# A three-kind attention layer on eight cores: a stick-breaking unit first, seven key blocks and q|gate accumulated in all eight PSUM banks, the forget columns with the third unit

## The chip, the cores and the metric

The program runs on the 8 NeuronCores of one Trainium2 chip, all with the same instructions, on two dies of four cores each. There is no communication between the cores. The metric is device time of the slowest core in microseconds (us). The time before is the median of three runs.

## The reference

One layer over x of 1024 rows by 1024 columns, in float32:

```python
h = rmsnorm(x, norm_g)
proj = h @ w_in                      # q, k, v, gate of 3 groups x 8 heads of 64, and 8 forget logits
o_sb = stick_breaking_attention(q_sb, k_sb, v_sb)            # weights from cumulated log(1 - sigmoid)
o_ch = chunked_relpos_attention(rms(q_ch), rms(k_ch), v_ch)  # band of 9 chunks of 64, softmax
log_f = log_sigmoid(f_logit + b_forget)                      # needs the 8 forget columns
o_fx = forgetting_attention(rms(q_fx), rms(k_fx), v_fx, log_f)  # softmax(scores + cum_i - cum_j)
mixed = concat(o_sb * silu(g_sb), o_ch * silu(g_ch), o_fx * silu(g_fx))
return x + mixed @ w_out
```

## The kernel before

**The split over cores.** Each core answers for one block of 128 query rows. It gets x rolled so that its own block is the last of eight blocks of 128 rows (OWN = 7), and computes keys and values of all eight blocks itself; queries and gates only of its own block. So nothing crosses between cores, and every core does nearly the same work.

**Products in three parts.** Each matrix is split into a high and a low part of TensorE's 32-bit format: ScalarE (ACT in the rows) writes the high part, VectorE (DVE) or GpSimd (POOL) the low one. A product over one k-tile of 128 is three matmuls: x high with w high, x low with w high, x high with w low. The split of x is L733 (high) and L907 (low), that of the weights L757 (high) and L914 (low).

**Units.** The 24 heads are worked in six units of four heads; UNIT names them as (kind, half). FOX is the forgetting attention, STICK the stick-breaking one, BAND the chunked one. For each unit the steps are: "proj", keys and values of one block (8 k-tiles x 3 matmuls of 512 columns, or in a FOX unit 0 a matmul of 264 columns, keys and forget columns, and one of 256, the values); "qg", queries and gates of the own block, 24 matmuls of 512 columns into PSUM bank 5; "kvev", ACT's copy of a block's keys and values out of PSUM (L776 to L787 where the unit carries forget columns, L782 otherwise); "kturn", transposes of the keys, which ACT (L816, L818) and DVE (L958, L960) copy out; "qev" and "qturn" the same for queries; then for each head scores, weights, their transposes ("pturn") and the product with the values. The heads of a unit run between the projection matmuls of the next one. The output projection with w_o ends the kernel.

**What the forget columns feed.** After all eight blocks of the unit that carries them: two steps "fturn" (eight transposes, L1178, copied to rb at L833), then "softplus" on ACT (an exponential, L838, a table load, a logarithm, L840), a running sum on DVE, a write to DRAM ("decay") and eight loads that spread it over the partitions ("bias").

**Order.** `plan()` gives each step a time out of a table AT and sorts; every engine walks the sorted list and issues its own part of each step in that order. Nothing is reordered later: an engine whose next instruction waits on a semaphore holds all behind it. SyncE (SP) issues all loads in that order too: pieces of x (16, of 256 KB), pieces of weights ("chunk", 256 KB each), and the eight blocks of x rows (512 KB each) of which ACT sums the squares (L739).

**The start before.** The first unit is (FOX, 0). FIRST = 4 blocks are accumulated side by side while the first halves of x and the keys' and values' weights arrive, k-tile by k-tile. The second halves of x and the unit's q|gate weights come after that; the other four blocks and q|gate follow, into banks that the first four have left.

Of the kernel before, what the change touches and what calls it, by code (L numbers as in the profile page):

```python
# [80 lines left out]
AT = {"p0": 0.755, "pk": 0.393, "kv1": 3.851, "kv1b": 0.158, "wom": 0.123, "womk": 0.358, "bl": 0.13, "vl": 0.349,  # L81
      "vlk": 0.026, "wor": 0.64, "work": 0.194, "wolo": -0.175, "wolo_m": -0.442, "wolo_r": 0.414, "rw0": 3.714,
      "xk": 0.233, "x1": 2.355, "x1k": 0.239, "rs0": 3.39, "rs1": 3.581, "rs2": 4.649, "rs3": 5.269, "n0": 2.9,
      "nk": 0.117, "n1": 4.096, "n1k": 0.332, "nl": 1.674, "nlk": 0.06, "lead": 0.923, "lead0": 1.413, "k1": 4.21,
      "kvev": 1.285, "knorm": 0.012, "kturn_stick": 0.325, "kturn": 0.032, "qg": 1.207, "qgw": 2.653, "kvw": 1.421,
      "qg0": 4.922, "qg0k": 0.369, "qev": -1.332, "qturn": -0.464, "fturn": 0.132, "decay": 0.317,
      "decay_sum": 0.002, "first": 0.807, "first_0": 1.328, "span": 1.75, "span_0": 1.466, "span_3": 1.095,
      "span_4": 0.845, "lag": 0.889, "half": 0.866, "values": 0.349, "recip": 0.962, "weigh": 0.46, "vsplit": 0.358,
      "gfin": -0.517, "gturn": 0.693, "gather": 0.249, "mixhi": 0.333, "first_5": 0.924, "span_5": 0.365,
      "lag_5": 0.482, "wox": 0.684, "woxk": 0.6, "wo0": -0.06, "wo": 0.137, "wo_late": 3.604, "wo_last": 4.134,  # L90
# [19 lines left out]
def plan():  # L110
# [21 lines left out]
    for j in range(NB // 2):  # L132
        at(AT[f"rs{j}"], "rs", j)
# [1160 lines left out]
```

## Time and profile before

| | |
|---|---|
| median of 3 runs | 416.96 us (416.52 to 417.53) |
| profiled execution, own time | 416.38 us |
| its span on the slowest core (core 1) | 414.6 us |
| spans of the eight cores | 410.4 to 414.6 us |
| median of cores 0 to 3, of cores 4 to 7 | 413.9 us, 413.8 us |

The span runs from a core's first to its last instruction; 1.8 us of the execution's own time lie around it. Rows of the profile below count from the start of the span and are of core 1 where nothing else is said. PE is TensorE's matmuls, PEld its weight loads, which run beside them.

### The profile page before, as it was taken

How to read it: one execution, taken by the hardware profiler on the slowest of the kernel's cores; microseconds unless marked ns; L12 is line 12 of the kernel's file. 1: busy time of each engine (PE TensorE's matmuls, PEld its weight loads, DVE VectorE, ACT ScalarE, POOL GpSimd, SP SyncE). 2: the span in 40 equal slices, each digit the busy share in tenths (PEclk: the TensorE clock that was granted, in tenths of full speed). 3: DMA queues.
4: the chain of work that ended last, by engine and by line, in shares of the span. 5: the costliest groups of instructions: out<-in, count | busy, mean ns of one | idle time of the engine just before them, and what ended most of it. 6: DMA issues, size and time to landing. Idle time of an engine off the chain costs nothing.

```text
span 414.6 us, 5922 instructions; the slowest of 8 cores (410.4 to 414.6 us)
## 1 busy us (share of the span) xinstructions
PE 378.2 (91%) x1980; PEld 312.0 (75%) x1980; DVE 260.1 (63%) x505; ACT 261.5 (63%) x508; POOL 132.2 (32%) x158
## 2 busy tenths in 40 slices
PE   5993889879999999999999999999999889985984
PEld 3993889758888877888887778877888668773772
DVE  2733454973555586666484485597658767676874
ACT  3647776974554676566393655587557866685861
POOL 2003652500001022112133236246223347386370
PEclk9987799999999999999999999999999999999999
DMA  7978373314216280111144010034337525649221
GB/s 167 262 248 262 132 212 97 101 35 146 79 26 228 52 214 23 28 43 28 51 136 119 27 51 25 28 102 127 103 126 211 177 77 140 164 127 248 103 78 51
DMA packets 23773, 48.20 MB, mean 116 GB/s; under 512 B 2864, under 2 KB 2864, under 8 KB 23744
## 3 DMA queue, kind: packets, MB, share of 16 engines
q1 hardware_dynamic: 23504, 47.82, 39.2%
q8 instruction: 16, 0.26, 0.2%
q14 instruction: 13, 0.11, 0.1%
q0 software_dynamic: 96, 0.01, 0.1%
q10 hardware_dynamic: 144, 0.00, 0.0%
HBM read 47.26 MB, written 0.56 MB: 115 GB/s over the span
## 4 chain that ended last, share of the span: by engine, by line
PE 59%; DVE 11%; ACT 11%; issue 7%; DMA 7%; POOL 4%; SPq 0%; ACTq 0%; DVEq 0%; POOLq 0%
PE ps L1136 32%; PE ps L1153 6%; PE ps L1192 5%; PE ps L1201 4%; PE ps L1214 4%; DMA rb<-xn 3%; PE ps L1130 2%; PE ps L1232 2%; PE ps L1134 2%; DMA wraw<-w_kv 2%; PE ps L1164 2%; DMA rawkv<-xT 2%; POOL z L706 2%; DVE kst L960 1%; ACT wkv L757 1%
## 5 line engine op out<-in xcount | busy, mean ns | idle before, releaser
L1136 PE MATMUL ps<-wkv,xs 128*128 128x512 f32 x816 | 213.8, 401 | 0.0
L1136 PEld LDWEIGHTS ps<-wkv,xs 128*128 128x128 f32 x816 | 148.5, 189 | 30.0
L1130 PE MATMUL ps<-wkv,xs 128*128 128x264 f32 x192 | 53.1, 311 | 9.7 <-ACT sq L787 6.6
L1134 PE MATMUL ps<-wkv,xs 128*128 128x256 f32 x192 | 52.0, 302 | 0.0
L1130 PEld LDWEIGHTS ps<-wkv,xs 128*128 128x128 f32 x192 | 40.7, 212 | 11.8 <-ACT sq L787 6.8
L671 POOL TENSOR_TENSOR kmr<-kms,mhalf 128x4 f32<-128x4 f32 x26 | 30.8, 1183 | 56.0 <-DVE kms L930 55.5
L1153 PE MATMUL ps<-wqg,xs 128*128 128x512 f32 x144 | 42.3, 402 | 2.3 <-DVE gate L946 1.4
L914 DVE TENSOR_TENSOR wqg<-wraw,wqg 128x512 fp32r<-128x512 f32 x48 | 37.0, 772 | 9.0 <-ACT wqg L757 8.5
L757 ACT ACTIVATE wkv<-wraw 128x512 fp32r<-128x512 f32 (+1 forms) x66 | 39.9, 631 | 2.9 <-PE ps L1136 1.4
L1134 PEld LDWEIGHTS ps<-wkv,xs 128*128 128x128 f32 x192 | 40.9, 213 | 0.3
L914 DVE TENSOR_TENSOR wkv<-wraw,wkv 128x512 fp32r<-128x512 f32 (+1 forms) x52 | 36.7, 731 | 5.0 <-ACT wkv L757 4.8
L867 ACT ACTIVATE pt<-ps 128x512 fp32r<-128x512 f32 (+1 forms) x44 | 24.1, 555 | 23.5 <-PE ps L1201 23.2
L818 ACT ACTIVATE kst<-ps,gain 64x256 fp32r<-64x256 f32 x52 | 24.5, 470 | 21.9 <-PE ps L1164 21.4
L1039 DVE TENSOR_TENSOR pt<-ps,pt 128x512 fp32r<-128x512 f32 (+1 forms) x44 | 27.5, 635 | 16.6 <-ACT pt L867 15.8
L960 DVE SCALAR_TENSOR_TENSOR kst<-ps,gain,kst 64x256 fp32r<-64x256 f32 x52 | 25.1, 483 | 17.3 <-ACT kst L818 16.6
L857 ACT ACTIVATE z<-z,small 128x1024 f32<-128x1024 f32 (+1 forms) x12 | 12.6, 1047 | 31.6 <-DVE small L1015 31.6
L706 POOL TENSOR_TENSOR z<-z,rb 128x1024 f32<-128x1024 f32 x8 | 17.5, 2182 | 44.4 <-DVE rb L1032 44.4
L757 ACT ACTIVATE wqg<-wraw 128x512 fp32r<-128x512 f32 x48 | 30.1, 631 | 2.0 <-PE ps L1153 1.6
L1153 PEld LDWEIGHTS ps<-wqg,xs 128*128 128x128 f32 x144 | 25.3, 189 | 7.0 <-issue 1.6
L782 ACT ACTIVATE rawkv<-ps,rsv 128x512 f32<-128x512 f32 x34 | 23.4, 689 | 9.7 <-PE ps L1136 9.3
L1192 PE MATMUL ps<-kst,qst 128*128 128x512 f32 (+1 forms) x96 | 26.2, 396 | 3.6 <-DVE kst L960 3.5
L1214 PE MATMUL ps<-pt,vst 128*128 128x256 f32 x148 | 24.5, 287 | 0.0
(126 smaller groups left out, 531.1 us busy)
## 6 DMA issues: line engine op xcount, KB each, us to landing
wraw<-w_qg SPq DMA_DIRECT2D x48, 256.0 KB, 5.0
wraw<-w_kv SPq DMA_DIRECT2D x40, 256.0 KB, 2.8
wraw<-w_o SPq DMA_DIRECT2D x24, 256.0 KB, 3.7
rawkv<-xT SPq DMA_DIRECT2D x16, 256.0 KB, 6.5
rb<-decay_scratch SPq DMA_DIRECT2D x8, 512.0 KB, 5.2
wraw<-w_kv SPq DMA_DIRECT2D x8, 260.0 KB, 7.1
z<-xn SPq DMA_DIRECT2D x4, 512.0 KB, 5.0
rb<-xn SPq DMA_DIRECT2D x4, 512.0 KB, 5.2
```

Source lines behind the costliest of these rows:

```text
L671: nc.gpsimd.tensor_tensor(kmr[:, i % 4, :], kms[:, :], mhalf[:, 0:HU], ALU.pow).then_inc(s_kmr, 1)
L706: nc.gpsimd.tensor_tensor(z[:, :], z[:, :], rb[:, 1:SEQ + 1], ALU.mult).then_inc(s_w, 1)
L757: nc.scalar.activation(hi, shaped(chunk_raw(c), hi), ACT.Copy).then_inc(s_whi, 1)
L914: nc.vector.tensor_tensor(lo, shaped(chunk_raw(c), lo), hi.bitcast(F32), ALU.subtract).then_inc(s_wlo, 1)
L960: ins = nc.vector.scalar_tensor_tensor(out=dst, in0=src, scalar=gain_of(u, 1)[rows, :], in1=hi, op0=ALU.mult, op1=ALU.subtract)
L1039: nc.vector.tensor_tensor(turned(n, h)[:, :, 1, :], psT(m)[:, 0:cnt * P].rearrange("p (b q) -> p b q", q=P), turned(n, h)[:, :, 0, :].bitc ...
L1130: nc.tensor.matmul(ps[:, at, 0:UW + HG], xk, wkv[:, k, w, 0:UW + HG], **flags)
L1134: ins = nc.tensor.matmul(kv_banks(u, b)[:, 1, :], xk, wkv[:, k, w, UW + HG:KVW], **flags)
L1136: ins = nc.tensor.matmul(ps[:, at, :], xk, wkv[:, k, w, 0:2 * UW], **flags)
L1153: ins = nc.tensor.matmul(psQ, xs[:, x, k, OWN * P:SEQ], wqg[:, k % 2, w, :], start=(k == 0 and q == 0), stop=(k == KT - 1 and q == 2))
L1192: ins = nc.tensor.matmul(psS[:, (h + 1) * HALF - wh:(h + 1) * HALF], qst[:, part, i, :], kst[:, place, at:at + wh], start=(part == 0), sto ...
L1214: ins = nc.tensor.matmul(psO[:, i * UW:(i + 1) * UW].rearrange("p (v q) -> p v q", q=P), split_v(n)[:, b - bl[0], :], w, start=(b == bl[0] ...
```

## The change

The units are put in another order: (STICK, 0), (STICK, 1), (FOX, 0), (FOX, 1), (BAND, 0), (BAND, 1). The unit with the forget columns is FU = 2, the third. Seven blocks (FIRST = 7) and q|gate of the first unit are accumulated side by side in all eight banks: for each k-tile 21 matmuls of keys and values and 3 of q|gate. Block 7 follows in bank 0, once block 2 has left it. Both halves of x and both kinds of weights are loaded interleaved: for each k the second half of x, the q|gate piece, the first half of x, the key and value piece. In the third unit the keys go with the forget columns (264 wide) into bank 0 or 1, and the values in a step of their own, "projv", 256 wide, into bank 5, after the block before has been evacuated; its q|gate goes into one of banks 0 and 1, after all its blocks. Two start times move (1.5 blocks after unit 0, 1 after unit 2), the mask of the forget rows has a load step of its own, and the numbers of AT are others throughout.

```diff
-UNIT = [(FOX, 0), (STICK, 0), (STICK, 1), (FOX, 1), (BAND, 0), (BAND, 1)]
+UNIT = [(STICK, 0), (STICK, 1), (FOX, 0), (FOX, 1), (BAND, 0), (BAND, 1)]
+FU = 2
-FIRST = 4
+FIRST = 7
+BANK0 = (6, 7, 0, 1, 2, 3, 4, 0)
...
+AT = {"p0": 0.412, "kv1": 0.013, "kv1b": 0.135, "wom": 0.115, "womk": 0.724, "bl": 0.403, "vl": 0.339, "vlk": 0.045,
...
     for k in range(KT):
-        at(xk * k, "x", k, 0)
-        at(xk * k + 0.01, "chunk", "kv", 0, k)
+        t = k * AT["xk"]
+        for h in range(2):
+            at(t + h * AT["x1"], "x", k, h)
+            at(t + h * AT["x1"] + 0.01, "chunk", *(("qg", 0, k) if h else ("kv", 0, k)))
         for b in range(FIRST):
-            at(AT["p0"] + AT["pk"] * k, "proj", 0, b, k)
-        at(AT["x1"] + AT["x1k"] * k, "x", k, 1)
+            at(AT["p0"] + k, "proj", 0, b, k)
+        at(AT["p0"] + k + 0.01, "qg", 0, k)
...
+                    if u == FU and b != bl[-1]:
+                        at(t + k / KT / 2, "proj", u, b, k)
+                        at(t + 0.5 + k / KT / 2, "projv", u, b, k)
+                    else:
+                        at(t + k / KT, "proj", u, b, k)
+                        if u == FU:
+                            at(t + 0.13 + k / KT, "projv", u, b, k)
...
+                        if u == 1 and b == 0:
+                            pe.wait_ge(s_kvev, BANK0.index(at) + 1)
+                        elif u == FU + 1 and b == 0:
+                            pe.wait_ge(s_kvev, g)
+                        elif u:
+                            pe.wait_ge(s_kvev, g - 1)
+                        if u == FU + 1 and b == 1:
+                            pe.wait_ge(s_qev, FU + 1)
+                            pe.wait_ge(s_gev, FU + 1)
...
+                        w0 = UW + HG if u == FU else 2 * UW
+                        ins = nc.tensor.matmul(ps[:, at, 0:w0], xk, wkv[:, k, w, 0:w0], **flags)
...
+                if kind == "projv":
+                    _, u, b, k = step
+                    if k == 0 and b == 0:
+                        pe.wait_ge(s_qev, u)
+                        pe.wait_ge(s_gev, u)
+                    elif k == 0:
+                        pe.wait_ge(s_kvev, EVAC["kvev", u, b])
+                    for q, (x, w) in enumerate(((0, 0), (1, 0), (0, 1))):
+                        ins = nc.tensor.matmul(ps[:, 5, 0:UW], xs[:, x, k, b * P:(b + 1) * P], wkv[:, k, w, UW + HG:KVW],
+                                               start=(k == 0 and q == 0), stop=(k == KT - 1 and q == 2))
...
                 if kind == "qg":
                     _, u, k = step
...
+                    if k == 0 and u == FU:
+                        pe.wait_ge(s_kvev, EVAC["kvev", u, OWN - 1] + 1)
```

TensorE's program at its very start, before: each row is a line, an operation and its output and operands; wkv and xs are the split weights and the split x.

```order
L1097 MATMUL ps<-gate 128x512 x2
L1130 MATMUL ps<-wkv,xs 128x264
L1134 MATMUL ps<-wkv,xs 128x256
L1130 MATMUL ps<-wkv,xs 128x264
L1134 MATMUL ps<-wkv,xs 128x256
L1130 MATMUL ps<-wkv,xs 128x264
```

The same place now; line 1153 is "proj", 1186 "qg", 1197 "kturn".

```order
L1115 MATMUL ps<-gate 128x512 x2
L1153 MATMUL ps<-wkv,xs 128x512 x21
L1186 MATMUL ps<-wqg,xs 128x512 x3
L1153 MATMUL ps<-wkv,xs 128x512 x21
L1186 MATMUL ps<-wqg,xs 128x512 x3
```

The pairs of 264 and 256 columns have become matmuls of 512, and q|gate, which stood behind the second four blocks, goes along with each k-tile; the pair of rows stands eight times.

ScalarE's program where the unit with the forget columns ends, before (L776 to L787 evacuate its last block, L833 is fturn, L838 and L840 softplus):

```order
L776 ACTIVATE fraw<-ps,rs 128x8
L779 ACTIVATE rawkv<-ps,rsv 128x256
L780 ACTIVATE rawkv<-ps,rsv 128x256
L787 ACTIVATE sq<-ps,rs8 128x256
L757 ACTIVATE wkv<-wraw 128x512
L833 ACTIVATE rb<-ps,bf 8x512 x2
L838 ACTIVATE rb<-rb 8x1024
L840 ACT_TABLE_LOAD
L840 ACTIVATE rb<-rb 8x1024
L827 ACTIVATE qst<-ps,gain 128x512
L757 ACTIVATE wqg<-wraw 128x512
```

And now (L793 to L804 the evacuation, L772 weight splits, L851 fturn, L856 and L858 softplus); the two splits in the last row but one and the ones ahead are of this unit's own q|gate weights, k-tiles 2 to 7:

```order
L793 ACTIVATE fraw<-ps,rs 128x8
L796 ACTIVATE rawkv<-ps,rsv 128x256
L797 ACTIVATE rawkv<-ps,rsv 128x256
L804 ACTIVATE sq<-ps,rs8 128x256
L772 ACTIVATE wqg<-wraw 128x512
L835 ACTIVATE kst<-ps,gain 64x2x128 x2
L772 ACTIVATE wqg<-wraw 128x512 x2
L851 ACTIVATE rb<-ps,bf 8x512 x2
L772 ACTIVATE wqg<-wraw 128x512
L856 ACT_TABLE_LOAD
L856 ACTIVATE rb<-rb 8x1024
L858 ACT_TABLE_LOAD
L858 ACTIVATE rb<-rb 8x1024
L772 ACTIVATE wqg<-wraw 128x512 x2
```

The splits of six of the eight q|gate k-tiles stand behind the last block's evacuation, and the last two of them behind both table loads, the exponential and the logarithm.

TensorE's program at that place now (L1167 is projv, L1211 fturn, L1204 qturn, L1225 the first scores of the unit):

```order
L1167 MATMUL ps<-wkv,xs 128x256 x3
L1186 MATMUL ps<-wqg,xs 128x512 x3
L1197 MATMUL ps<-ident,rawkv 128x128 x2
L1186 MATMUL ps<-wqg,xs 128x512 x6
L1211 MATMUL ps<-ident,fraw 8x128 x8
L1186 MATMUL ps<-wqg,xs 128x512 x15
L1153 MATMUL ps<-wkv,xs 128x512 x3
```

Before, blocks of the next unit (L1136) stood between these steps; now q|gate of the same unit stands there alone, and the next unit's projection begins after it.

## Rows read from the trace of the kernel before

**Rows 1.** The page, part 1: busy time of each engine.
```profile
PE 378.2 (91%) x1980; PEld 312.0 (75%) x1980; DVE 260.1 (63%) x505; ACT 261.5 (63%) x508; POOL 132.2 (32%) x158
```

**Rows 2.** Stretches, core 1: length, busy PE, PEld, DVE, ACT, POOL, clock, DMA, GB/s.
```profile
8.30:13.40 5.10, 5.08 (x23) 5.10 (x24) 3.97 (x6) 3.94 (x6) 0.00 (x0) 1.00 1.10 307
...
18.70:30.80 12.10, 12.10 (x93) 12.10 (x93) 4.93 (x8) 5.57 (x10) 0.00 (x0) 0.81 0.78 239
...
35.10:41.80 6.70, 0.07 (x2) 0.03 (x1) 2.74 (x6) 6.55 (x16) 2.48 (x5) 0.66 0.77 254
41.80:47.50 5.70, 5.70 (x26) 5.70 (x27) 1.83 (x5) 3.75 (x9) 3.20 (x5) 0.50 0.62 214
47.50:60.00 12.50, 9.98 (x74) 9.17 (x73) 7.54 (x16) 11.09 (x24) 6.62 (x10) 1.00 0.51 151
...
75.00:92.20 17.20, 13.08 (x73) 10.45 (x71) 15.18 (x24) 14.83 (x25) 4.18 (x5) 0.99 0.22 64
92.20:95.30 3.10, 3.05 (x7) 2.48 (x8) 0.00 (x0) 0.00 (x0) 0.00 (x0) 0.50 0.64 211
95.30:200.00 104.70, 103.89 (x523) 84.95 (x523) 63.08 (x110) 60.79 (x111) 16.19 (x19) 1.00 0.30 84
```

**Rows 3.** Waits of TensorE: its line, what it waited for: us, times, longest.
```profile
PE ps L1130 <- ACT sq L787: 6.6, 1, 6.6
```

**Rows 4.** Timeline of the start, core 1: start, duration, instruction, idle before, releaser.
```profile
8.32 0.56 PE L1130 MATMUL ps<-wkv,xs 128*128 128x264 f32 x1 [3.06 <-ACT wkv L757]
...
10.12 0.64 ACT L757 ACTIVATE wkv<-wraw 128x520 fp32r<-128x520 f32 x1 [0.77 <-DMA wraw<-w_kv]
```

**Rows 5.** Timeline of TensorE: pairs and runs on core 1, the last two on core 0.
```profile
14.04 0.28 PE L1130 MATMUL ps<-wkv,xs 128*128 128x264 f32 x1
...
14.28 0.29 PE L1130 MATMUL ps<-wkv,xs 128*128 128x264 f32 x1
...
96.91 5.81 PE L1136 MATMUL ps<-wkv,xs 128*128 128x512 f32 x24
...
219.29 0.96 PE L1136 MATMUL ps<-wkv,xs 128*128 128x512 f32 x3
220.07 0.96 PE L1153 MATMUL ps<-wqg,xs 128*128 128x512 f32 x3
```

**Rows 6.** Timeline of ScalarE, core 1, two places.
```profile
57.18 1.08 ACT L739 ACTIVATE rb<-rb 128x1024 f32<-128x1024 f32 x1
...
58.22 1.16 ACT L757 ACTIVATE wqg<-wraw 128x512 fp32r<-128x512 f32 x2
...
159.00 0.69 ACT L782 ACTIVATE rawkv<-ps,rsv 128x512 f32<-128x512 f32 x1
159.57 0.32 ACT L892 ACTIVATE mix<-tmp 128x128 fp32r<-128x128 f32 x1
160.34 0.77 ACT L816 ACTIVATE kst<-ps 64x256 fp32r<-64x256 f32 x2 [0.45 <-PE ps L1164]
```

**Rows 7.** Timeline of ScalarE and TensorE around fturn and the first scores, core 1.
```profile
79.52 0.27 ACT L776 ACTIVATE fraw<-ps,rs 128x8 f32<-128x8 f32 x1
80.76 0.65 ACT L757 ACTIVATE wkv<-wraw 128x512 fp32r<-128x512 f32 x1
81.03 1.03 PE L1178 MATMUL ps<-ident,fraw 128*8 128x128 f32 x8 [1.60 <-ACT sq L787]
81.66 1.25 ACT L833 ACTIVATE rb<-ps,bf 8x512 f32<-8x512 f32 x2 [0.26 <-PE ps L1178]
82.95 1.06 ACT L838 ACTIVATE rb<-rb 8x1024 f32<-8x1024 f32 x1
84.03 1.28 ACT L840 ACT_TABLE_LOAD   x1
85.32 1.06 ACT L840 ACTIVATE rb<-rb 8x1024 f32<-8x1024 f32 x1
92.25 2.08 PE L1192 MATMUL ps<-kst,qst 128*128 128x512 f32 x4 [2.56 <-DVE kst L960]
```

More of the change, by code:

```diff
@@ L76, in width @@
     return P * len(blocks(n // HU))
[L81 to L90, printed above, removed]
[17 rows of a table removed]
+AT = {"p0": 0.412, "kv1": 0.013, "kv1b": 0.135, "wom": 0.115, "womk": 0.724, "bl": 0.403, "vl": 0.339, "vlk": 0.045,
+      "wor": 0.591, "work": 0.185, "wolo": -0.441, "wolo_m": -1.34, "wolo_r": 0.177, "rw0": 3.435, "xk": 0.661,
+      "x1": -0.078, "x1k": 0.188, "n0": 1.481, "nk": 1.015, "nl": 0.032, "nlk": 0.872, "lead": 1.308, "k1": 0.202,
+      "kvev": 2.288, "knorm": 0.054, "kturn_stick": 0.222, "kturn": 0.356, "qg": 1.505, "qgw": 2.844, "kvw": 1.604,
+      "qev": -1.45, "qturn": 0.062, "fturn": -0.681, "decay": -0.493, "decay_sum": 0.164, "first": 0.806,
+      "first_2": 1.332, "span": 1.745, "span_2": 1.447, "span_3": 1.096, "span_4": 0.853, "lag": -0.426,
+      "half": 0.746, "values": 0.259, "recip": 1.179, "weigh": 0.426, "vsplit": 1.226, "gfin": -1.293,
+      "gturn": 0.244, "gather": 0.391, "mixhi": 0.511, "first_5": 1.009, "span_5": 0.355, "lag_5": 0.499,
+      "wox": 0.772, "woxk": 0.433, "wo0": -0.098, "wo": 0.145, "wo_late": 4.111, "wo_last": 4.38, "qturn_2": 0.962,
[14 rows of a table added]
+      "kvev_last": 0.533, "kturn_last": 0.832, "knorm_last": 0.127, "knorm_3": -0.034, "qg_1": 0.559,
+      "half_5": 0.039, "kvw_3": 1.096, "gturn_1": 0.591, "weigh_1": -0.01, "weigh_0": -0.013, "knorm_5": 0.056,
+      "rsl": 0.176, "k1b": 0.149, "mask": 0.328, "lead0": 0.48}
@@ L132, in plan @@
     for j in range(NB // 2):
[L133 removed]
+        at(rows[2 * j + 1] + AT["rsl"], "rs", j)
     for b in range(FIRST):
[L135 to L137 removed]
+        at(KT + AT["kv1"] + AT["kv1b"] * b, "kvev", 0, b)
+        at(KT + AT["k1"] + AT["k1b"] * b, "kturn", 0, b)
     start = [0.0]
     for u in range(1, NU + 1):
[L140 removed]
+        start.append(start[-1] + len(blocks(u - 1)) + (1.5 if u == 1 else 1 if u - 1 == FU else 0))
     for u in range(NU):
@@ L174, in plan @@
                 else:
-                    at((s - 0.3 if u == 0 else s - 0.9) if i == 0 else s - when("span", u) + 0.06, "bias", n)
+                    at((s - 0.3 if u == FU else s - 0.9) if i == 0 else s - when("span", u) + 0.06, "bias", n)
                 at(s + when("recip", u), "recip", n)
@@ L188, in plan @@
                 at(g + when("mixhi", u), "mixhi", n // 2)
-    at(start[1] + AT["fturn"], "fturn", 0)
-    at(start[1] + AT["fturn"] + 0.05, "fturn", 1)
-    at(start[1] + AT["decay"], "softplus")
-    at(start[1] + AT["decay"] + AT["decay_sum"], "decay")
+    t = start[FU + 1]
+    at(t - 1 + AT["mask"], "mask")
+    at(t + AT["fturn"], "fturn", 0)
+    at(t + AT["fturn"] + 0.05, "fturn", 1)
+    at(t + AT["decay"], "softplus")
+    at(t + AT["decay"] + AT["decay_sum"], "decay")
     end = start[NU]
@@ L1095, in _ @@
             for bank in (4, 5):
-                nc.tensor.matmul(ps[:, bank, :], gate[:, 0, 0:P], gate[:, :, :].rearrange("p a c -> p (a c)"), start=True, stop=False)
+                nc.tensor.matmul(ps[:, bank, :], gate[:, 0, 0:P], gate[:, :, :].rearrange("p a c -> p (a c)"), start=True, stop=True)
             pe.wait_ge(s_const, 3)
```

123 lines of the change are left out of this document (59 added, 64 removed), and 31 rows, old and new, of the table AT.

## The prediction, as put on record before the changed kernel ran

> **What bounds the kernel now.** I read the page first: TensorE is busy 91% of the span [rows 1], no other engine above 63%. So the time is TensorE's work plus the places where it stands still or runs at a lower clock. The stretches of core 1 [rows 2] show where these are: nearly all in the first 95 us. From 95.3 on it is busy 103.89 of 104.70 us at full clock. Before that the reader is to see three losses. From 35.1 to 41.8 it does nothing, 6.7 us; the list of waits names the cause, the evacuation of the fourth block [rows 3]: the first four blocks are done, and ACT works through row squares, splits of x and copies ahead of the banks that the next matmuls want. Behind that gap the granted clock is 0.50 (1.2 GHz) for 5.7 us. From 47.5 to 60.0 it is busy 9.98 of 12.50. The profiled execution took 416.38 us with a span of 414.6, the median is 416.96; I make the sum against the span 414.6 and carry the difference in us over to the median.
>
> **The start.** The first real matmul ran at 8.32, when the first pieces of x and of keys' and values' weights were there and split [rows 4]. Now these two are the third and the fourth load, behind x's other half and the q|gate piece. The second weight piece before was also the fourth load; its split began at 10.12 and took 0.64 [rows 4]. So the first matmul comes at 10.8, 2.5 us later.
>
> The opening then holds 8 k-tiles x 24 = 192 matmuls 512 wide. At full clock one costs (5.81 - 0.40)/23 = 0.235 us, where 0.40 is what the last one drains [rows 5]. The first 5.1 us before ran 23 narrow matmuls at 0.22 each [rows 2], against 0.12 later (two starts 0.24 apart for a pair, [rows 5]): the array ran at half speed there, though that row's clock says 1.00. I take 12 wide matmuls in the same 5.1 us, and 180 x 0.235 = 42.3. The stretch at 0.81 (12.1 us, [rows 2]) comes again, as every core is as dense here; a wide matmul there costs (220.07 - 219.29)/3 = 0.26 [rows 5], so 12 to 15 us lose 1.2 to 1.4: I take 1.3. The opening ends at 10.8 + 5.1 + 42.3 + 1.3 = 59.5. A k-tile is 24 x 0.235 = 5.6 us of TensorE, for which ACT has four splits and some of a row square, 4 x 0.52 + 1.04 = 3.1 (the second of two splits in a row adds 1.16 - 0.64 = 0.52, [rows 4, 6]), so neither ACT nor DVE is late. The loads needed until about 50 us are 32 pieces of 0.26 MB and four blocks of rows of 0.52, 10.5 MB or some 225 GB/s from 3 us on; the trace shows 239 to 307 while it loads hard [rows 2]. So TensorE is the limit, and the gap of 6.7, the 2.5 of the third loss and the half clock behind them are gone.
>
> **From the opening to the first scores.** Eight full banks then leave at once. TensorE has 48 wide matmuls (block 7, and one block of the next unit), 8 pairs of key transposes and the query's, about 48 x 0.235 + 1.4 = 12.7 us. ACT has, by [rows 6]: eight evacuations at 159.57 - 159.00 = 0.57, eight key copies of 0.67 (0.77 less what drains under the next), nine weight splits at 0.52, one row square 58.22 - 57.18 = 1.04, and three copies for query and gate, about 1.3; then DVE's last half, 0.5, and at the start the last matmul's 0.4. That is 4.6 + 5.4 + 4.7 + 1.0 + 1.3 + 0.5 + 0.4 = 17.9 us. ACT sets it, TensorE idles some 5 of the 18 us, in pieces, and the first scores come at 59.5 + 17.9 = 77.4. Before they came at 92.25 [rows 7].
>
> **The rest.** What followed the first scores before is 414.6 - 92.25 = 322.35 us. To it:
> - the 3.1 us at clock 0.50 right behind 92.2 [rows 2] came of a pause of 2.56 [rows 7]; it goes: -1.5
> - before had run 252 wide matmuls or pairs by its first scores, the changed one 240: 12 x 0.235 = +2.8
> - the 192 narrow pairs now lie here, 0.24 a pair for 0.235: +1.0; eight fturn transposes, 1.03 less a drain: +0.8
> - the third unit's end, worked out below: +6.4, and the half clock behind it, by the stretch behind 92.2: +1.4
> - its last block is interleaved, so projv starts three narrow matmuls (0.36 us) after the keys' and waits for the whole evacuation of block 6, 1.24 us [rows 7], with its start: +0.8
> - ACT gets 4.7 us of softplus in a stretch where it is over half busy; I allow +0.6 for what is late behind it (between 0 and 1.5).
>
> **The third unit's end.** Since all blocks and then q|gate stand in a row on TensorE, and there are only two q|gate buffers, TensorE has nothing but q|gate to do and needs each split. ACT stands between: after the last values' matmul it has the evacuation, 80.76 - 79.52 = 1.24 (and 0.2 to begin), the split of k-tile 2, the keys' copies, two more splits, the fturn copies, the split of k-tile 5, then table load, exponential, table load and logarithm, and only then the split of k-tile 6. With [rows 7] for what isn't above: 0.2 + 1.24 + 0.58 + 0.67 + 1.16 + 1.15 + 0.58 + (1.29 + 1.08 + 1.29 + 1.08 = 4.7) + 0.58 = 10.9, and 0.7 for DVE's low half: 11.6 us. TensorE has six k-tiles at 0.7, two transposes and fturn in that time, 4.2 + 0.2 + 0.8 = 5.2. It idles 6.4 us, some 4 of them in one piece ahead of k-tile 6. Before, the same softplus [rows 7] stood beside projection blocks whose weights were split ahead, and cost only fturn's 1.6. The bounds: 1.6, if something fills in, and 11.6 - 4.2 = 7.4.
> ACT's program order decides this: the two late splits aren't held by data but by what stands ahead of them. The Trainium skill says the same of the hardware, in "TensorE: Matmul & The Clock Gate", the section on the array's architectural detail: the queues of ScalarE and VectorE are strictly first in, first out. By a freer queue the sum would be 3 to 4 us less.
>
> **The sum.** 77.4 + 322.35 - 1.5 + 2.8 + 1.0 + 0.8 + 6.4 + 1.4 + 0.8 + 0.6 = 412.0, against 414.6: 2.6 us less. On the median: 416.96 - 2.6 = **414.3 us**. So the start gives about 15 us earlier scores, of which 3 are work put off, and the third unit takes back some 9.
>
> **Rivals.**
> - *The clock falls in the handover behind the opening* (slower). TensorE would be busy 12.7 of 17.9 us in small pieces. At half clock its 48 matmuls cost 20.5 and with the turns about 22.5 us, more than ACT's 17.9: TensorE becomes the limit and the first scores come 4.6 later, 416.6 or 419.0 on the median. It decides as soon as the handover costs 2.6 more. For it: a pause of 2.56 was enough for 0.50 at 92.2 [rows 2, 7]. Against it: 47.5 to 60.0 and 75.0 to 92.2, busy 80% and 76%, ran at 1.00 and 0.99.
> - *The clock of 0.81 stays through the opening.* 180 matmuls at 0.26 in place of 0.235 cost 4.5, of which 1.3 are in the sum: +3.2, so 417.5. For it: it came 10 us after the start of work and lasted 12.1 us. Against it: it ended at 30.8 with TensorE still busy, and 95.3 to 200.0, denser still, shows 1.00 [rows 2]. The Trainium skill is for the rival: "TensorE: Matmul & The Clock Gate", Part 1, has a limiter that takes a die to 13/16 of its clock once three of its cores run dense matmuls, for as long as the load lasts. By that rule the opening costs 3.2 more and the rest too; the trace has the value, not the duration.
> - *Loads or row squares starve the opening.* Were the rate the 214 GB/s of 41.8 to 47.5 [rows 2], 10.5 MB would be there at 52 us, when the last k-tile should start at 54. Just enough; with a burst late, +3: 417.3. Since all rows wait their turn behind ACT's splits, the same holds there.
> - *The third unit's end costs what the first's did*, 1.6 in place of 6.4, and leaves the clock alone: 414.3 - 4.8 - 1.4 = 408.1. For it: the bound above. Against it: ACT's order.
>
> **How the numbers follow.** A measurement of this kernel tells 0.2%, 0.8 us, from no change. Chances: my forecast 0.50, its own range 411.5 to 417.0, 0.39 of it faster by over 0.8, 0.08 within, 0.03 beyond; the clock falling in the handover 0.18, all slower; 0.81 throughout 0.15, of which 0.04 is within and 0.11 slower; starved 0.07, 0.02 within and 0.05 slower; the cheap end 0.10, all faster. Faster 0.49, same 0.14, slower 0.37. The range takes in the forecast's and the three slower cases and leaves the cheap end out: 410.8 to 420.3.
>
> **What would show it.** TensorE's first real matmul at 10.8, no gap over 1 us until about 59.5, and one stretch of 0.81 of 12 to 15 us in it; ACT without a pause from there to the first scores at about 77, with TensorE idle some 5 us in small waits on evacuations and key copies, the clock at 1.00; in the third unit's end waits of TensorE on q|gate splits of 6.4 in all, the longest of about 4 behind the logarithm, and a clock of 0.50 for about 3 us behind it. First scores later than 80, or 0.50 in the handover, means the first rival; an opening over 61 with clock 0.81 in over 20 us of it the second. The prediction is wrong too if later units, whose order the new table also moves, pause more than the 0.8 of 105 us that they do now; I counted nothing for them.

## The result, and the profile after

| | before | after |
|---|---|---|
| median | 416.74 us (415.17 to 427.13, 10 runs) | 418.77 us (417.92 to 432.31, 10 runs) |
| ratio | | 1.0047, interval 1.0033 to 1.0062 |
| span, slowest core; median of the cores | 414.6; 413.9 | 417.3 (core 6); 415.2 |

The change made the kernel slower by 0.47%, some 2 us; 414.3, faster, was forecast. The ratio leaves out the slow executions, such as the changed kernel's two highest, in which the clock of cores 2 and 3 was 0.91 in the mean and that of the others 0.97 to 0.98.

The page of the changed kernel, busy time and the slices for TensorE and its clock, against [rows 1]:

```profile
PE 380.2 (91%) x1980; PEld 311.8 (75%) x1980; DVE 267.6 (64%) x505; ACT 260.8 (62%) x508; POOL 125.0 (30%) x158
...
PE   3999987999999999998579999999999799995995
...
PEclk9799998999999999999969999999999999999799
```

The loss of the start is gone (from the second slice to the nineteenth none is below 7), and there is a new hole at the slices 20 and 21, 198 to 219 us. The stretches of core 6 show the opening and what follows it (columns as in [rows 2]):

```profile
18.00:30.80 12.80, 12.80 (x57) 10.39 (x56) 5.64 (x9) 7.71 (x14) 1.36 (x4) 1.00 0.98 303
30.80:57.60 26.80, 26.80 (x118) 21.63 (x117) 9.94 (x16) 14.53 (x26) 2.75 (x8) 1.00 0.72 202
57.60:76.90 19.30, 15.62 (x69) 11.82 (x68) 14.25 (x28) 18.49 (x38) 2.32 (x7) 0.91 0.56 156
```

From 18.0 to 57.6 TensorE is never idle, with the clock at 1.00; ScalarE is busy 18.49 of the next 19.30 us. TensorE's timeline at the places that answer to [rows 4, 5, 7], start, duration and idle time before:

```profile
10.89 7.21 PE L1153 MATMUL ps<-wkv,xs 128*128 128x512 f32 x21 [5.63 <-ACT wkv L772]
...
57.57 0.60 PE L1197 MATMUL ps<-ident,rawkv 128*128 128x128 f32 x4
59.76 0.44 PE L1197 MATMUL ps<-ident,rawkv 128*128 128x128 f32 x2 [1.59 <-DVE kst L975]
...
76.92 1.08 PE L1225 MATMUL ps<-kst,qst 128*128 128x512 f32 x4
...
116.61 4.35 PE L1153 MATMUL ps<-wkv,xs 128*128 128x512 f32 x18
120.79 0.60 PE L1234 MATMUL ps<-ident,z 128*128 128x128 f32 x4
...
142.21 3.11 PE L1153 MATMUL ps<-wkv,xs 128*128 128x264 f32 x24
145.16 3.00 PE L1167 MATMUL ps<-wkv,xs 128*128 128x256 f32 x24
148.16 0.63 PE L1234 MATMUL ps<-ident,z 128*128 128x128 f32 x4
```

The first real matmul stands at 10.89, the end of the opening at 57.57, the first scores at 76.92. Core 6 is the latest of the eight here: the others have their first real matmul at 9.1 to 10.3 and the end of the opening at 55.2 to 56.8. The third unit's end, the same engine:

```profile
199.80 0.96 PE L1186 MATMUL ps<-wqg,xs 128*128 128x512 f32 x3 [1.06 <-DVE wqg L931]
201.83 0.97 PE L1186 MATMUL ps<-wqg,xs 128*128 128x512 f32 x3 [1.07 <-DVE wqg L931]
202.64 1.04 PE L1211 MATMUL ps<-ident,fraw 128*8 128x128 f32 x8
203.95 1.66 PE L1186 MATMUL ps<-wqg,xs 128*128 128x512 f32 x6 [0.28 <-DVE wqg L931]
206.58 0.96 PE L1186 MATMUL ps<-wqg,xs 128*128 128x512 f32 x3 [0.97 <-DVE wqg L931]
211.62 2.93 PE L1186 MATMUL ps<-wqg,xs 128*128 128x512 f32 x6 [4.08 <-DVE wqg L931]
214.35 1.48 PE L1153 MATMUL ps<-wkv,xs 128*128 128x512 f32 x3
```

Its waits on q|gate splits are 1.06 + 1.07 + 0.28 + 0.97 + 4.08 = 7.5 us, and behind the last of them six matmuls take 2.73 us from start to start, twice the usual 1.4: the clock is at 0.50 (1.2 GHz). In the list of waits over the whole span the same wait is at the head, with one more of 0.8 elsewhere, and ScalarE's timeline shows what the longest one is:

```profile
PE ps L1186 <- DVE wqg L931: 8.2, 6, 4.1
```

```profile
205.61 1.28 ACT L856 ACT_TABLE_LOAD   x1
206.90 1.06 ACT L856 ACTIVATE rb<-rb 8x1024 f32<-8x1024 f32 x1
207.98 1.28 ACT L858 ACT_TABLE_LOAD   x1
209.27 1.05 ACT L858 ACTIVATE rb<-rb 8x1024 f32<-8x1024 f32 x1
210.24 1.13 ACT L772 ACTIVATE wqg<-wraw 128x512 fp32r<-128x512 f32 x2
```

The first scores of each unit make a ruler for all kernels of this study. The numbers are medians over the eight cores, worked out from the timelines (us from the start of the span). The last two columns are stages: each core's own time from its second unit's first scores to its third's, and from there to its fourth's, and then the median.

| kernel | 1st unit | 2nd | 3rd | 4th | 6th | span | 2nd to 3rd | 3rd to 4th |
|---|---|---|---|---|---|---|---|---|
| before | 91.0 | 154.0 | 218.2 | 287.8 | 386.4 | 413.9 | 64.1 | 69.5 |
| changed | 75.9 | 139.1 | 223.7 | 288.9 | 388.6 | 415.2 | 84.5 | 65.2 |
| old_opening | 79.6 | 142.8 | 228.3 | 293.4 | 392.7 | 419.8 | 85.9 | 65.1 |
| old_late_table | 75.7 | 138.9 | 223.5 | 290.8 | 389.6 | 417.0 | 84.5 | 67.1 |
| softplus_late | 75.8 | 139.0 | 225.5 | 290.7 | 390.6 | 417.7 | 86.7 | 65.3 |
| interleaved_end | 75.5 | 138.7 | 226.6 | 292.5 | 392.0 | 418.8 | 87.9 | 65.2 |
| keys_first | 72.3 | 135.6 | 219.7 | 284.9 | 385.1 | 412.1 | 84.4 | 65.1 |
| keys_first_again | 72.5 | 135.8 | 220.2 | 285.5 | 385.9 | 412.5 | 84.4 | 65.0 |
| softplus_behind_q | 72.7 | 135.9 | 218.5 | 285.7 | 385.9 | 412.5 | 82.6 | 66.7 |
| heads_later | 71.6 | 134.9 | 217.8 | 288.5 | 388.1 | 414.8 | 82.6 | 70.5 |
| filled_pause | 72.6 | 135.8 | 219.1 | 284.1 | 383.8 | 410.6 | 83.2 | 65.0 |
| no_tables | 72.8 | 136.0 | 216.5 | 281.6 | 381.1 | 408.0 | 80.5 | 65.0 |
| split_softplus | 72.4 | 135.7 | 218.4 | 283.5 | 383.0 | 410.5 | 82.5 | 65.1 |

The two profiles of keys_first differ by 0.2 to 0.8 us in the columns of first scores and by 0.1 at most in the stages, so small effects are read from the stages below.

The changed kernel is 15.1 us ahead at the first scores and has lost all of it by the fourth unit's: 213.0 us against 196.8. It lies between the second and the third unit's first scores, 84.5 us for 64.1; the stage behind that gives 4.3 back. Part of the 84.5 is only order, since q|gate of the third unit now stands ahead of the next unit's blocks.

### The profile page after: what moved, and what is told of

It reads as the page before. It is cut to its first block, busy times and chain, and to the rows that moved or that the text cites. A ratio compares the mean times of both kernels' runs of the same rounds, so it can differ in the third digit from the quotient of the medians.

```text
span 417.3 us, 5935 instructions; the slowest of 8 cores (414.2 to 417.3 us)
## 1 busy us (share of the span) xinstructions
PE 380.2 (91%) x1980; PEld 311.8 (75%) x1980; DVE 267.6 (64%) x505; ACT 260.8 (62%) x508; POOL 125.0 (30%) x158
## 4 chain that ended last, share of the span: by engine, by line
PE 66%; DVE 14%; ACT 7%; issue 7%; DMA 3%; POOL 1%; SPq 0%; ACTq 0%; DVEq 0%; POOLq 0%
PE ps L1153 40%; PE ps L1186 6%; PE ps L1167 5%; PE ps L1225 4%; PE ps L1247 3%; PE ps L1234 3%; DVE wkv L931 2%; PE ps L1197 2%; PE ps L1265 2%; DMA wraw<-w_kv 2%; DVE kst L977 2%; DVE pt L1057 2%; DVE z L1029 1%; DMA rb<-decay_scratch 1%; ACT pt L884 1%
## 5 line engine op out<-in xcount | busy, mean ns | idle before, releaser
L1153 PE MATMUL ps<-wkv,xs 128*128 128x512 f32 (+1 forms) x1008 | 245.9, 384 | 5.8 <-ACT wkv L772 5.6
L1153 PEld LDWEIGHTS ps<-wkv,xs 128*128 128x128 f32 x1008 | 176.1, 192 | 38.4 <-issue 7.2
L931 DVE TENSOR_TENSOR wqg<-wraw,wqg 128x512 fp32r<-128x512 f32 x48 | 39.1, 819 | 19.8 <-ACT wqg L772 19.3
L772 ACT ACTIVATE wkv<-wraw 128x512 fp32r<-128x512 f32 (+1 forms) x66 | 39.9, 627 | 7.2 <-PE ps L1265 3.3
L686 POOL TENSOR_TENSOR kmr<-kms,mhalf 128x4 f32<-128x4 f32 x26 | 29.0, 1114 | 45.6 <-DVE kms L947 45.2
L772 ACT ACTIVATE wqg<-wraw 128x512 fp32r<-128x512 f32 x48 | 30.0, 627 | 18.0 <-PE ps L1186 17.6
L1186 PEld LDWEIGHTS ps<-wqg,xs 128*128 128x128 f32 x144 | 26.7, 194 | 16.5 <-DVE wqg L931 9.7
L721 POOL TENSOR_TENSOR z<-z,rb 128x1024 f32<-128x1024 f32 x8 | 16.0, 2003 | 58.8 <-DVE rb L1050 58.8
L1167 PE MATMUL ps<-wkv,xs 128*128 128x256 f32 x192 | 26.7, 284 | 0.5 <-ACT sq L804 0.5
L1225 PE MATMUL ps<-kst,qst 128*128 128x512 f32 (+1 forms) x96 | 25.0, 383 | 0.9 <-DVE kst L977 0.9
L1234 PE MATMUL ps<-ident,z 128*128 128x128 f32 x148 | 22.9, 274 | 2.4 <-DVE kst L977 1.1
L1167 PEld LDWEIGHTS ps<-wkv,xs 128*128 128x128 f32 x192 | 24.4, 189 | 0.9 <-ACT sq L804 0.7
L1247 PEld LDWEIGHTS ps<-pt,vst 128*128 128x128 f32 x148 | 21.6, 189 | 2.7 <-DVE pt L1057 0.5
```

Of the source, the lines that this page charges most:

```text
L686: nc.gpsimd.tensor_tensor(kmr[:, i % 4, :], kms[:, :], mhalf[:, 0:HU], ALU.pow).then_inc(s_kmr, 1)
L772: nc.scalar.activation(hi, shaped(chunk_raw(c), hi), ACT.Copy).then_inc(s_whi, 1)
L931: nc.vector.tensor_tensor(lo, shaped(chunk_raw(c), lo), hi.bitcast(F32), ALU.subtract).then_inc(s_wlo, 1)
L1153: ins = nc.tensor.matmul(ps[:, at, 0:w0], xk, wkv[:, k, w, 0:w0], **flags)
L1167: ins = nc.tensor.matmul(ps[:, 5, 0:UW], xs[:, x, k, b * P:(b + 1) * P], wkv[:, k, w, UW + HG:KVW], start=(k == 0 and q == 0), stop=(k == ...
L1186: ins = nc.tensor.matmul(ps_q(u), xs[:, x, k, OWN * P:SEQ], wqg[:, k % 2, w, :], start=(k == 0 and q == 0), stop=(k == KT - 1 and q == 2))
```

## The experiments

Ratios are to the kernel before on the same chip, with their 95% intervals.

**Is the late loss the new numbers of the late units?** The table's entries for units 3 to 5 and the output projection were set back, for example:

```diff
-"gturn_3": 0.977, "qgw_3": 1.105, "recip_4": 0.431, "wo_late": 4.111
+"gturn_3": 0.467, "qgw_3": 0.995, "recip_4": 0.078, "wo_late": 3.604
```

> The changed kernel with the numbers of the table that order units 3 to 5 and the output projection taken from the kernel before. Theory A (the new numbers of the late units cost what is lost behind the fourth unit's first scores, 0.5 to 2 us): 1 to 2 us faster. Theory B (the late loss comes of where the clock falls, or is noise of single cores; the numbers do nothing): within 0.8 us.

Measured 1.0069 (1.0048 to 1.0090); the fourth unit's first scores come at 290.8 in place of 288.9. Theory A is wrong: nothing got faster. Theory B said within 0.8 us; 1.0069 against 1.0047 is 0.9 us, with intervals that overlap, and in the profile the new numbers save 1.9 us, all between the third and the fourth unit's first scores (67.1 against 65.2). They aren't where the loss is.

**Is softplus in the wrong place?** One number:

```diff
-"decay": -0.493
+"decay": -0.3
```

> The changed kernel with softplus (table load, exponential, table load, logarithm) ordered behind the last q|gate splits of the third unit instead of between those of k-tiles 5 and 6. Theory (ACT's program order is what the third unit's end costs): the pause of TensorE of 4.08 us ahead of k-tile 6 falls below 1 us, and the clock of 0.50 behind it, worth about 3 us, goes with it or is halved: 3 to 6 us faster than the changed kernel, first scores of the third unit at 219 to 221 instead of 224.6. Rival (the forget chain itself is the limit, or q|gate is starved by its two buffers anyway): the wait only moves to the copies behind softplus or to the first scores, 0 to 1 us.

Measured 1.0098 (1.0075 to 1.0121): slower than the changed kernel. The pause ahead of k-tile 6 did go. TensorE's timeline shows where it went:

```profile
209.01 0.96 PE L1186 MATMUL ps<-wqg,xs 128*128 128x512 f32 x3 [0.75 <-DVE wqg L931]
...
222.11 1.08 PE L1204 MATMUL ps<-ident,qn 128*128 128x128 f32 x4 [5.65 <-POOL qn L711]
```

The copy of the query out of PSUM stands behind softplus on ScalarE, the sums of its squares behind the running sum on VectorE, and GpSimd's norm behind these; the transposes of the query wait 5.65 us. My theory that only the two splits suffer was wrong, its rival right, and more than right: the wait grew. So softplus is a chain of some 8 us on two engines (4.7 on ScalarE, then 1.2 and 2.3 of sums on VectorE beside an earlier 1.5) in a place where every step of the query needs both. There is a third table load besides, 1.28 us at 215.41, back from the logarithm to the gate's function (L819); the changed kernel has it too, at 217.1 on core 0, and the prediction didn't count it.

**Is it that TensorE has nothing beside q|gate?** The extra block of time behind the third unit was taken out, and the projection of the fourth unit's first block put between the q|gate k-tiles, with softplus behind them. Eight numbers of the table and the times of the fourth unit's weights moved with it; the lines that matter most:

```diff
-        start.append(start[-1] + len(blocks(u - 1)) + (1.5 if u == 1 else 1 if u - 1 == FU else 0))
+        start.append(start[-1] + len(blocks(u - 1)) + (1.5 if u == 1 else 0))
...
+                    elif u == FU + 1 and b == bl[0]:
+                        at(t + 0.2 + 0.1 * k, "proj", u, b, k)
```

> The changed kernel with q|gate of the third unit interleaved with the first key block of the fourth, k-tile by k-tile, and softplus behind it: TensorE then has 1.4 us of work for each pair of splits. Theory (the waits at the third unit's end are splits that TensorE has nothing beside): the waits on q|gate splits, 7.5 us in the changed kernel, fall below 2, no half clock there, 6 to 9 us faster than the changed kernel. Rival (ACT has as much work as time there, so that its backlog sets the first scores of the third unit whatever TensorE has beside it): less than 2 us better than with softplus late alone.

Measured 1.0158 (1.0135 to 1.0180). The waits on q|gate splits fell to 1.3 us, as the theory said, but the time rose, and the half clock stayed (6.8 us or longer on all eight cores), both against it. The list of TensorE's waits, 195 to 240 us:

```profile
PE ps L1155 <- DVE gate L965: 7.8, 1, 7.8
PE ps L1199 <- POOL rawkv L692: 2.0, 1, 2.0
PE ps L1188 <- DVE wqg L933: 1.3, 2, 1.0
```

The next block wants the bank that holds q|gate, which is free only when query and gate are evacuated, and that stands behind softplus. With TensorE's cover spent earlier, the wait is 7.8 in one piece. So the idle time there follows the backlog of ScalarE and VectorE, as the rival said; more matmuls at one spot don't remove it. As several steps moved in this one kernel, it doesn't price any of them alone.

**What do the pieces of the pause cost?** From here on the base is keys_first (below), whose third unit ends as the changed kernel's does, with a pause of 4.07 ahead of k-tile 6:

```profile
208.78 2.93 PE L1186 MATMUL ps<-wqg,xs 128*128 128x512 f32 x6 [4.07 <-DVE wqg L931]
```

First the table loads, with absolute values in place of the exponential and the logarithm, so that this kernel leaves softplus out of what it computes:

```diff
-                    nc.scalar.activation(row, row, ACT.Exp, scale=-1.0).then_inc(s_fa, 1)
+                    nc.scalar.activation(row, row, ACT.Abs).then_inc(s_fa, 1)
-                    nc.scalar.activation(row, row, ACT.Ln, bias=1.0).then_inc(s_fa, 1)
+                    nc.scalar.activation(row, row, ACT.Abs).then_inc(s_fa, 1)
```

> The kernel keys_first with the exponential and the logarithm of softplus replaced by absolute values, which leaves out that part of the computation and with it both table loads ahead of k-tile 6 (2 x 1.28 us) while the two passes over the row stay. Theory (the pause is what ScalarE has ahead of the split of k-tile 6, one for one): pause 4.07 - 2.6 = 1.5 us; 2.5 us faster, and up to 1.7 more if the half clock behind it becomes shorter. Rival (something else, the load of the weights or VectorE's half, ends the pause): less than 1 us.

Measured 0.9870 (0.9829 to 0.9912) against 0.9959 for keys_first: 0.9%, 3.7 us; the stage takes 80.5 for 84.4. TensorE's waits there, 195 to 225:

```profile
PE ps L1186 <- DVE wqg L931: 4.7, 5, 1.4
```

The longest is 1.4 where it was 4.07: 2.7 for the 2.6 us of loads, one for one. The stage gains some 1.2 on top. In this kernel the half clock behind the pause is gone on six of eight cores, and the third table load has moved from ahead of the gate's copy to behind it; this run can't tell the two apart, the next one can. Then the clock by itself, with 16 matmuls that nothing reads put where the pause is:

```diff
+                    if u == FU and k == 6:
+                        pe.wait_ge(s_kvev, EVAC["kvev", FU, OWN] + 1)
+                        for _ in range(FILL):
+                            nc.tensor.matmul(ps[:, 5, :], xs[:, 0, 0, 0:P], xs[:, 0, 0, 0:HALF], start=True, stop=True)
```

> The kernel keys_first with 16 matmuls 512 wide that nothing reads, into bank 5, at the place of the pause ahead of k-tile 6: 3.8 us of work where TensorE stood 4.07. Theory (part of the price of the pause is the half clock behind it, 6.8 us long): that stretch at 0.50 goes or shrinks, the first scores of the third unit come 2 to 3.4 us earlier. Rival (the clock falls there for another reason, the shorter waits around k-tiles 2 to 5): no change, or slower by up to 0.5.

TensorE's timeline of this kernel:

```profile
204.81 3.80 PE L1186 MATMUL ps<-xs 128*128 128x512 f32 x16
209.06 1.67 PE L1191 MATMUL ps<-wqg,xs 128*128 128x512 f32 x6 [0.45 <-DVE wqg L932]
...
218.16 0.63 PE L1209 MATMUL ps<-ident,qn 128*128 128x128 f32 x4 [0.96 <-POOL qn L712]
```

Six matmuls take 1.5 us from start to start and not 2.7, and on six of eight cores the half clock is gone from that place (before it was there on all, 3.4 to 6.8 us long). The stage gains only 1.2 us (83.2 for 84.4), since 0.96 turns up as a wait on the query's norm. The time shows nothing: 0.9967 (0.9941 to 0.9994) against 0.9959. So what the clock's fall costs at this place is 1 us or so, not 3: the theory's mechanism held, its size did not.

**Where can softplus go?** Behind the copies of query and gate, on both engines:

```diff
-"decay": -0.493
+"decay": 0.09
```

> The kernel keys_first with softplus and the running sum ordered behind the evacuation of query and gate of the third unit (on both ScalarE and VectorE), so that neither a q|gate split nor the query's norm stands behind them. Theory (softplus with its sum is some 9 us of serial work of the two engines that costs whatever is ordered behind it; the forget bias itself has slack): the pause of 4.07 us ahead of k-tile 6 and the one of 5.65 ahead of the query's transposes that softplus_late had are both gone; 4 to 7 us faster than keys_first, about 409 to 411. Rival (the bias then comes late for the first head's softmax, and the heads of the third unit with it): a new pause of TensorE of 3 us or more within the third unit's heads, and the gain under 2 us.

Measured 0.9991 (0.9972 to 1.0009), where keys_first had 0.9959 and 0.9967: no gain, and the intervals overlap, so it isn't shown to be worse either. The stage up to the third unit's first scores gains 1.8 us (82.6 for 84.4), the next loses 1.6 to 1.7 (66.7 for 65.1 and 65.0). On TensorE a wait stands ahead of the scores, on the query's copy; softplus is ahead of that one now:

```profile
218.96 1.19 PE L1225 MATMUL ps<-kst,qst 128*128 128x512 f32 x4 [3.68 <-DVE qst L985]
```

The next kernel gives it cover with two numbers more, on top of that edit:

```diff
-"first_2": 1.332, "span_2": 1.447
+"first_2": 1.8, "span_2": 1.33
```

> The kernel softplus_behind_q with the first scores of the third unit put one half block later and its heads closer together (two numbers), so that TensorE has a whole block of projection to do while ScalarE runs softplus. Theory (the 3.68 us before the first scores there were ScalarE's 4.7 of softplus ahead of the query's copy, and only want cover): that pause goes, and the 1.97 behind it shrinks; 3 to 4 us faster than softplus_behind_q, about 1 to 2 faster than keys_first. Rival (ScalarE and VectorE have no slack left in that unit, what is put off comes back as waits on key copies and transposed weights): within 1 us of softplus_behind_q.

Measured 1.0059 (1.0030 to 1.0089), slower than softplus_behind_q. The pause shrank from 3.68 to 0.89, and another came, on TensorE and, from GpSimd's timeline, its cause:

```profile
220.54 1.21 PE L1225 MATMUL ps<-kst,qst 128*128 128x512 f32 x4 [0.89 <-DVE qst L985]
...
234.55 0.66 PE L1197 MATMUL ps<-ident,rawkv 128*128 128x128 f32 x2 [4.91 <-POOL rawkv L690]
```

```profile
231.79 0.51 POOL L716 TENSOR_SCALAR_AFFINE_SELECT rb<-rb 128x128 f32<-128x128 f32 x1 [5.64 <-DMA rb<-decay_scratch]
232.27 1.44 POOL L686 TENSOR_TENSOR kmr<-kms,mhalf 128x4 f32<-128x4 f32 x1
```

GpSimd masks the forget bias as each head's copy arrives, in order, and waits for the load; the key norms of the fourth unit's blocks stand behind that. Before, a stick-breaking unit followed the first one, whose keys have no norm, and GpSimd could wait 12.81 and 6.06 us for those loads without harm. Behind it there is now a unit whose keys want one. In this order, then, the bias has no slack. That the late softplus causes this pause isn't shown: the two numbers place the bias's loads as well as the scores, and in keys_first, whose running sum starts 6.2 us earlier (210.75 against 216.97), GpSimd waits 5.51 for the second load too, while TensorE's wait there is 0.5 to 0.7. In softplus_behind_q, with the same softplus and the old two numbers, no core waits over 2.0 there.

**The opening.** The order of the loads and splits within a k-tile, one number:

```diff
-"x1": -0.078
+"x1": 0.1
```

> The changed kernel with the loads and splits of each k-tile in the order x first half, keys' and values' weights, x second half, q|gate weights (one number of the table). Theory (the first matmul waits for the fourth load, and TensorE limits the opening from then on): first real matmul at about 8.3 instead of 10.9, all later milestones 2 to 2.5 us earlier. Rival (loads limit the opening, or the second half of x is then late for blocks 4 to 6): TensorE starts at 8.3 but waits 1 to 2.5 us within the first k-tiles, 0 to 1 us in all.

Measured 0.9959 (0.9942 to 0.9975), and a second time, beside other kernels, 0.9967 (0.9948 to 0.9987):

> The kernel keys_first once more, beside the other two on the same chip: 0.4% faster than before again (0.994 to 0.998) if that result holds.

```profile
7.83 7.40 PE L1153 MATMUL ps<-wkv,xs 128*128 128x512 f32 x21 [2.56 <-ACT wkv L772]
15.06 0.86 PE L1186 MATMUL ps<-wqg,xs 128*128 128x512 f32 x3
```

On core 4, the slowest, the first matmul comes at 7.83 and nothing waits in the opening after it. By the medians of the cores the first matmul is 2.5 us earlier (7.0 for 9.6), the first scores are 3.6 earlier and the span 3.1. This one number turns the change from slower to faster than before.

**The unit order without the new opening.** The old opening (four blocks, then the rest) was put back under the new order:

```diff
-FIRST = 7
-BANK0 = (6, 7, 0, 1, 2, 3, 4, 0)
+FIRST = 4
+BANK0 = (2, 3, 0, 1, 2, 3, 2, 0)
```

> The new order of units with its third unit as changed, but with the opening of the kernel before: four blocks side by side while the first halves of x arrive, then the second halves, the other four blocks and q|gate (one 512-wide matmul where the kernel before had a pair). Theory (the change is two nearly independent parts, an opening that brings the first scores 15 us forward and a third unit's end that takes about 16 back): first scores at 89 to 93, as before, and the rest as in the changed kernel: about 430, 3% slower than before. Rival (the late end is a consequence of the early opening, so that without it the loss isn't there): within 4 us of the kernel before.

Measured 1.0165 (1.0121 to 1.0210), 1.2% slower than the changed kernel. That the parts are independent held: from the first scores on it takes 340.2 us, the changed kernel 339.3. My size for them did not: the first scores come at 79.6 and not at 89 to 93, with a pause on a copy of the first blocks in it, 9.4 us on core 5 and 6.4 to 7.4 on cores 0, 2 and 4:

```profile
PE ps L1186 <- DVE wqg L931: 10.1, 7, 4.2
PE ps L1153 <- ACT rawkv L799: 9.4, 1, 9.4
```

So of the 15.1 us that the start gains, 3.7 are the seven blocks and the eight banks, and 11.4 come with the new first unit: no forget columns, no norms and no softplus in it, 12 matmuls fewer (2.8 us, put off), and no stretch at 0.81, which before took 12 to 15 us on every core, and which old_opening doesn't show (on core 1, 93 narrow matmuls in 12.10 us [rows 2], 0.8 more than at 0.122 each). These weren't taken apart.

**The best version.** Softplus cut in two, each half ahead of something that can bear it:

```diff
-    at(t + AT["decay"] + AT["decay_sum"], "decay")
+    at(t - 0.3, "log")
+    at(t - 0.29, "decay")
...
-                    act.wait_ge(s_fa, 1)
-                    nc.scalar.activation(row, row, ACT.Ln, bias=1.0).then_inc(s_fa, 1)
+                if kind == "log":
+                    row = rb[0:HG, 0:SEQ]
+                    act.wait_ge(s_fa, 1)
+                    nc.scalar.activation(row, row, ACT.Ln, bias=1.0).then_inc(s_fa, 1)
```

> The kernel keys_first with softplus cut in two: table load and exponential stay where they are, behind the split of k-tile 5; the second table load and the logarithm go behind the splits of k-tiles 6 and 7. Theory (each half stands ahead of something: only 2.36 us stay ahead of k-tile 6, and the other 2.36 are covered by the matmuls of k-tiles 6 and 7 and what follows, while the forget bias comes only about 1 us later and stays ahead of the first softmax): pause ahead of k-tile 6 1.7 us in place of 4.07, first scores of the third unit 1 to 2.5 us earlier than in keys_first, ratio to before about 0.991 to 0.995. Rival (the query's norm and copies behind the logarithm and the running sum take it back, as in softplus_late): a new wait of over 1.5 us ahead of the query's transposes, and no gain over keys_first.

```profile
206.95 1.66 PE L1189 MATMUL ps<-wqg,xs 128*128 128x512 f32 x6 [1.85 <-DVE wqg L934]
...
217.66 0.63 PE L1207 MATMUL ps<-ident,qn 128*128 128x128 f32 x4 [2.48 <-POOL qn L712]
```

```profile
205.38 2.29 PE L1189 MATMUL ps<-wqg,xs 128*128 128x512 f32 x6 [1.71 <-DVE wqg L934]
...
216.09 0.63 PE L1207 MATMUL ps<-ident,qn 128*128 128x128 f32 x4 [1.00 <-POOL qn L712]
```

The first two lines are of core 0, the slowest, the others of core 4, which stands for most. Measured 0.9929 (0.9905 to 0.9953), 0.7% faster than before and the lowest ratio of the kernels that compute the whole, though its interval overlaps that of keys_first. The pause ahead of k-tile 6 is 1.7 on six cores, as the theory had it, and 1.9 on the other two. At the query's transposes 1.0 comes back on six cores, less than the rival's 1.5; core 0 alone has its 2.48, and there the two waits, 4.33, are no less than the 4.07 they replace. By the medians the stage gains 1.9 us (82.5 for 84.4), for the shorter waits and for a half clock that is 3.4 us long behind the pause on six cores, where in keys_first it was 6.8 on seven.

## Why the prediction was wrong

**The opening** went as said, on the slowest core. The first matmul was forecast at 10.8 and came at 10.89; but that is the latest of eight cores, whose median is 9.6 for 7.5 before, so the closeness is in part luck. The end was forecast at 59.5 and came at 57.57, because the stretch at 0.81 (1.3 us) did not come and a wide matmul takes 4.18/18 = 0.232, not 0.235 (0.5 in all).

**From there to the first scores**, forecast 17.9 with ScalarE setting it: 19.3 on core 6, ScalarE busy 18.49 of it. The first scores, forecast at 77.4, came at 76.92: two misses, 1.9 too long and 1.4 too short, that nearly cancel. The first rival was half seen: the clock did fall to 0.50 there, on five of eight cores for 3.4 us. These five take 19.3 to 19.5 us from the end of the opening to the first scores, the other three 18.9, so the fall cost 0.6 and not the rival's 4.6, which needed the whole stretch at half speed; the other 0.8 or so of the 1.4 is not explained. The second rival's 0.81 appeared in none of the profiles here but the one before.

**The rest** is where the forecast failed. It put 12.3 us between the first scores and the fourth unit's over what before takes; measured 16.4 (212.8 on core 6, 196.4 on core 1 before). The step that failed is the third unit's end with the half clock behind it and the price of the narrow pairs, by three terms of the sum:

- the waits on q|gate splits, forecast 6.4, were 7.5. The longest was forecast at about 4 behind the logarithm, and is 4.08: the mechanism and its place were right.
- the half clock behind it, forecast 1.4 from a stretch of 3.1 us, lasted 6.8 us on most cores. On core 6 it begins at 210.1, while TensorE still stands idle; from 211.62 to its end at 216.9 half speed loses 2.6. The filled pause puts what is really saved without it at 1.2 us of the stage, since something else waits next. So this term was short by 1.2 on TensorE's own account, and how much of that reaches the end isn't settled.
- the narrow pairs, forecast 1.0 more than wide matmuls: (148.16 - 142.21)/24 = 0.248 a pair there, 0.244 in the stretches that I measured elsewhere, so 2.3 to 3 for 192 pairs. I had set 0.24 for a pair, which was 0.004 to 0.008 low, against 0.235 for a wide one, which was 0.003 high.

These make 1.1 + 0 to 1.2 + 1.3 to 2.0, so 2.4 to 4.3 of the 4.1 that are missing. The two waits that I added for projv (0.8) and for what is late (0.6) are 0.50 and about 0.9. One more thing has to come out of these terms. The kernel before has a second stretch at 0.81 that I overlooked, on cores 0 and 1:

```profile
215.80:220.90 5.10, 5.10 (x23) 4.19 (x22) 3.21 (x6) 2.52 (x5) 0.00 (x0) 0.81 0.85 242
```

Its 16 wide matmuls from 216.57 take 0.6 us longer than at 0.232, and the changed kernel has no such stretch. So 0.4 to 2.3 us of this part stay open.

The last miss is the end. From the fourth unit's first scores to the end core 6 takes 127.5 us for the 125.9 of core 1 before; by each core's own time the medians are 126.6 and 125.8. I had counted nothing for the late units. In the last unit the clock falls to 0.50 at 381 to 384 us on seven of the eight cores, on three of them for 6.8 us, where before it fell so late on three cores; core 6, the slowest, is one of the three:

```profile
385.21 2.91 PE L1265 MATMUL ps<-xs,mix 128*128 128x512 f32 x6
```

Six matmuls in 2.91 us, not 1.6. Why the clock falls there on more cores now was not found; it isn't the new numbers of the late units, as in old_late_table it falls there on all eight.

**What softplus cost before** was read wrong. The prediction gives it as fturn's wait of 1.6. But that wait ends before softplus begins, and the 2.56 us ahead of the first scores [rows 7] are a wait on a key copy that stands behind the running sum on VectorE:

```profile
87.67 2.27 DVE L992 TENSOR_TENSOR_SCAN rb<-z 8x1023 f32<-8x1023 f32 x1
...
89.87 0.71 DVE L968 SCALAR_TENSOR_TENSOR qst<-ps,gain,qst 128x512 fp32r<-128x512 f32 x1
...
91.21 0.98 DVE L960 SCALAR_TENSOR_TENSOR kst<-ps,gain,kst 64x256 fp32r<-64x256 f32 x2
```

So the old place may have been far from free: with the half clock behind that pause, softplus may have cost up to 4.1 us there. No run takes it out of the kernel before, so this stays a reading of its order.

**What the forecast got wrong in kind** is not the sum but what it said of the way out. It took the cost at the third unit's end for one of program order, 3 to 4 us to be had with a freer queue. The rule of the Trainium skill that it leaned on ("TensorE: Matmul & The Clock Gate", the section on architectural detail: ScalarE's and VectorE's queues strictly first in, first out) holds in the rows shown here; but putting softplus elsewhere in such queues mostly names another victim: split, query's norm or query's copy. Of five moves, each against its own base, three were slower (softplus_late, interleaved_end, heads_later), one made no difference that the times can tell (softplus_behind_q), and one gained about 1.9 us in the stage (split_softplus), less than the 3 to 4. As for the limiter of the same page, Part 1, which takes a die to 13/16 for as long as dense work lasts on three cores or more: the profiled execution of the changed kernel doesn't agree, with 39.6 us of unbroken matmuls at 1.00 on core 6, from 18.0 to 57.6, and no 0.81 on any of the eight cores. In the one before 0.81 does come in the opening on all eight, but ends after 12 to 15 us with TensorE still busy.

## What to carry to other kernels

When a serial step (here table load, exponential, table load, logarithm, running sum, load) is moved to another stage, ask first what stands behind it in the queues of both its engines, in the old place and in the new one, and what TensorE has in hand meanwhile; a wait that names a key copy can be the step's own cost. In a stage where ScalarE sets the time, none of the places tried was free: what helped was to cut the step into pieces that fit what TensorE still has in hand. Watch the queue of every engine that waits for its result. And order the loads of an opening so that the first matmul needs the first two of them; here that brought the first matmul 2.5 us forward and the end 3.1.
